# First w_in chunks issued early and a new timetable for the first tile's mixer in a hybrid decoder layer

### What does this kernel compute?

```python
def _layer(x, ...):                                   # D_MODEL 1024, SEQ 2048, D_FF 2816
    xn = _rmsnorm(x, norm1_g)
    z = jnp.einsum('btd,de->bte', xn, w_in)           # 1792 columns
    xr, gr, q, k, v = jnp.split(z, IN_SPLITS, axis=-1)
    xc, new_conv = _causal_conv(xr, conv_buf, conv_w, conv_b)
    hs, h_last = _rglru(xc, h0, gate_a_w, gate_a_b, gate_x_w, gate_x_b, lru_lambda)
    rec = hs * jax.nn.gelu(gr)
    att, new_k, new_v = _prompt_attention(q, k, v, attn_sinks)   # window 128, 8 heads, 2 kv heads
    mix = jnp.concatenate([_rmsnorm(rec, rec_norm_g), _rmsnorm(att, attn_norm_g)], axis=-1)
    h = x + jnp.einsum('bte,ed->btd', mix, w_out)
    hn = _rmsnorm(h, norm2_g)
    ff = jax.nn.silu(hn @ w_gate) * (hn @ w_up)
    return h + ff @ w_down, new_k, new_v, new_conv, h_last
# _rglru: r, i = sigmoid(block_diag(x)); log_a = -8 r softplus(-lru_lambda)
#         h_t = exp(log_a) h_(t-1) + sqrt(-expm1(2 log_a)) i x
```

### What does the change do?

The first four chunks of w_in are issued at the head of GpSimd's program, and the other ten keep a place in the timetable in another order. The recurrence constants (DER) are computed in a task `derive` in the timetable instead of ahead of it. The sample's norm 1 moves from slot 4 to 22. The scaling of block 1 of the first tile's norm moves from ScalarE to VectorE. The starts of the other tasks of stage -1 are shifted by a slot or a few, and `STAGE_AT` gives slots to single steps of it. The entries of stages 0 to 2 are written anew with the same numbers.

```diff
--- before.py
+++ after.py
@@ -118,22 +118,59 @@
 NLOAD = 14
 
 NW = 9
+NWIN0 = 4
 UNITS = 68
 NSLOT = {-1: 52, 0: 68, 1: 68, 2: 68, 3: 68, 4: 14}
 RT = 1
 STEADY = {"kv": 0, "q": 1, "rg": (4, 16), "rstat": 31, "att": (10, 17, 20, 27, 32, 37, 42, 46), "tail": (34, 35, 45, 54),
           "wout": (39, 41, 51, 60), "n2": (53, 55, 57, 62), "n1": (29, 38, 48, 56), "xres": (12, 13, 14, 15)}
-STARTS = {-1: {"n1a": (0, 1, 2, 3), "sn": 4, "winl": (1, 1, 2, 2, 3, 3, 4, 4, 5, 5, 6, 6, 7, 7), "woutl": 8, "woutc": (17, 26, 27, 28, 30, 34, 35, 36), "lead": 28, "xstg": (10, 10, 10, 10),
-               "kv": 10, "q": 10, "rg": (8, 20), "rstat": 34, "att": (13, 15, 18, 19, 24, 26, 30, 32), "tail": (35, 36, 37, 38),
-               "wout": (40, 41, 42, 43), "n2": (42, 44, 45, 46), "n1": (26, 31, 36, 40), "kv+": 45, "q+": 46},
+STARTS = {-1: {"n1a": (0, 0, 2, 4), "derive": 4, "sn": 22, "winl": (0, 0, 1, 8, 9, 1, 9, 0, 0, 14), "woutl": 1,
+               "woutc": (15, 25, 28, 28, 30, 36, 38, 40), "lead": 29, "xstg": (14, 25, 10, 8), "kv": 13,
+               "q": 10, "rg": (9, 19), "rstat": 33, "att": (14, 15, 17, 19, 25, 26, 30, 32),
+               "tail": (35, 36, 37, 39), "wout": (40, 40, 41, 44), "n2": (41, 43, 44, 45),
+               "n1": (26, 31, 36, 40), "kv+": 45, "q+": 46},
           0: {"rg": (4, 18), "rstat": 33, "att": (10, 15, 20, 26, 34, 37, 40, 46), "tail": (36, 37, 45, 54),
-              "wout": (42, 44, 51, 59), "n2": (53, 55, 57, 61), "n1": (35, 41, 46, 52), "xres": (23, 24, 25, 38)},
-          1: {"kv": 0, "q": 1, "rg": (3, 18), "rstat": 33, "att": (8, 13, 20, 28, 35, 38, 42, 47), "tail": (36, 38, 46, 55),
-              "wout": (44, 46, 54, 61), "n2": (53, 55, 57, 63), "n1": (28, 38, 50, 56), "xres": (12, 13, 14, 15)},
-          2: STEADY}
+               "wout": (42, 44, 51, 59), "n2": (53, 55, 57, 61), "n1": (35, 41, 46, 52),
+               "xres": (23, 24, 25, 38)},
+          1: {"kv": 0, "q": 1, "rg": (3, 18), "rstat": 33, "att": (8, 13, 20, 28, 35, 38, 42, 47),
+               "tail": (36, 38, 46, 55), "wout": (44, 46, 54, 61), "n2": (53, 55, 57, 63),
+               "n1": (28, 38, 50, 56), "xres": (12, 13, 14, 15)},
+          2: {"kv": 0, "q": 1, "rg": (4, 16), "rstat": 31, "att": (10, 17, 20, 27, 32, 37, 42, 46),
+               "tail": (34, 35, 45, 54), "wout": (39, 41, 51, 60), "n2": (53, 55, 57, 62),
+               "n1": (29, 38, 48, 56), "xres": (12, 13, 14, 15)}}
 SMP_SLOT = (*range(2, 27), 30, 31, 32, 36, 37)
 N2S_SLOT = 38
-STAGE_AT = {}
+STAGE_AT = {(-1, "att", 0, 0): (1, 1, 2, 3, 5, 5, 6),
+            (-1, "att", 0, 1): (0, 0, 2, 4, 6, 6, 7),
+            (-1, "att", 0, 2): (0, 1, 1, 3, 5, 5, 6),
+            (-1, "att", 0, 3): (0, 1, 2, 3, 3, 5, 7),
+            (-1, "att", 0, 4): (1, 2, 2, 4, 4, 7, 8),
+            (-1, "att", 0, 5): (1, 2, 4, 5, 7, 7, 9),
+            (-1, "att", 0, 7): (0, 1, 2, 4, 4, 5, 7),
+            (-1, "kv", 0): (1, 2, 2, 5, 5),
+            (-1, "norm", "n1", 0, 0): (1, 2, 2, 2, 2),
+            (-1, "norm", "n1", 0, 1): (2, 2, 3, 3, 5),
+            (-1, "norm", "n1", 0, 2): (0, 1, 2, 5, 7),
+            (-1, "norm", "n1", 0, 3): (0, 1, 1, 5, 5),
+            (-1, "norm", "n1", 1, 0): (0, 2, 2, 3, 3),
+            (-1, "norm", "n1", 1, 1): (1, 2, 6, 6, 6),
+            (-1, "norm", "n1", 1, 2): (1, 1, 3, 4, 8),
+            (-1, "norm", "n1", 1, 3): (1, 1, 3, 3, 5),
+            (-1, "norm", "n2", 0, 0): (1, 1, 1, 3, 3),
+            (-1, "norm", "n2", 0, 1): (1, 2, 2, 3, 4),
+            (-1, "norm", "n2", 0, 2): (0, 1, 2, 4, 4),
+            (-1, "norm", "n2", 0, 3): (0, 1, 1, 4, 5),
+            (-1, "rg", 0, 0): (0, 1, 2, 3, 3, 4, 5, 6, 7, 8, 9, 9, 11, 12, 13),
+            (-1, "rg", 0, 2): (0, 1, 2, 3, 4, 5, 5, 7, 8, 9, 10, 11, 12, 13, 14),
+            (-1, "rstat", 0): (0, 1, 4),
+            (-1, "tail", 0, 0): (0, 2, 3, 4, 5),
+            (-1, "tail", 0, 1): (1, 1, 3, 3, 4),
+            (-1, "tail", 0, 2): (0, 1, 2, 3, 4),
+            (-1, "tail", 0, 3): (1, 2, 3, 4, 5),
+            (-1, "wout", 0, 0): (0, 1),
+            (-1, "wout", 0, 1): (1, 1),
+            (-1, "wout", 0, 2): (0, 1),
+            (-1, "wout", 0, 3): (0, 1)}
 
 
 def timetable(t):
@@ -167,9 +204,10 @@
         at = STARTS[t]
         for s in range(4):
             task(at["n1a"][s], 5, "norm", "n1", 0, s)
+        task(at["derive"], 3, "derive")
         task(at["sn"], 5, "norm", "sn", 0, 0)
-        for n in range(14):
-            task(at["winl"][n], 1, "winl", n)
+        for n in range(NWIN0, 14):
+            task(at["winl"][n - NWIN0], 1, "winl", n)
         task(at["woutl"], 1, "woutl")
         for k in range(8):
             task(at["woutc"][k], 1, "woutc", k)
@@ -339,7 +377,7 @@
 
     def scaled_on_act(kind, u, s):
 
-        return kind == "n1" and (u > 0 or s % 2 == 1)
+        return kind == "n1" and (u > 0 or s == 3)
 
     def scaled(kind, u, s):
 
@@ -932,13 +970,17 @@
                     r = slice(g * 64, (g + 1) * 64)
                     e.copy(ATTS[r], by_head(MB.of(("s_pv",)))[r, :, g, :]).then_inc(*done("s_atts", g))
 
-        act.wait_ge(*after("der0"))
-        act.wait_ge(*after("l_cols"))
-        e.activation(DER[:, 20:24], COLS[:, 28:32], AF.Exp, scale=-1.0).then_inc(*done("der_e"))
-        act.wait_ge(*after("der_e"))
-        e.activation(DER[:, 24:28], DER[:, 20:24], AF.Ln, bias=1.0, scale=1.0).then_inc(*done("der_l"))
-        act.wait_ge(*after("der"))
-        walk(e, {"norm": norm, "kv": kv, "q": q, "rg": rg, "att": att, "tail": tail, "ffn": ffn, "sffn": sffn, "smp": smp})
+        def derive(k):
+            if k == 0:
+                act.wait_ge(*after("der0"))
+                act.wait_ge(*after("l_cols"))
+                e.activation(DER[:, 20:24], COLS[:, 28:32], AF.Exp, scale=-1.0).then_inc(*done("der_e"))
+                act.wait_ge(*after("der_e"))
+                e.activation(DER[:, 24:28], DER[:, 20:24], AF.Ln, bias=1.0, scale=1.0).then_inc(*done("der_l"))
+            if k == 2:
+                act.wait_ge(*after("der"))
+
+        walk(e, {"derive": derive, "norm": norm, "kv": kv, "q": q, "rg": rg, "att": att, "tail": tail, "ffn": ffn, "sffn": sffn, "smp": smp})
 
 
     def dve_program(e):
@@ -1214,12 +1256,16 @@
         dve.wait_ge(*after("l_cols"))
         e.tensor_scalar(NSINK[:, 0:8], COLS[:, 48:56], -1.0, None, ALU.mult).then_inc(*done("nsink"))
         e.tensor_scalar(DER[:, 0:8], COLS[:, 20:28], 0.5, None, ALU.mult).then_inc(*done("der0"))
-        dve.wait_ge(*after("der_l"))
-        e.tensor_scalar(DER[:, 8:12], DER[:, 24:28], -4.0, None, ALU.mult).then_inc(*done("der_c", 0))
-        e.tensor_scalar(DER[:, 12:16], DER[:, 24:28], -8.0, None, ALU.mult).then_inc(*done("der_c", 1))
-        e.memset(DER[:, 18:19], 0.25).then_inc(*done("der"))
-        dve.wait_ge(*after("der"))
-        walk(e, {"norm": norm, "woutc": woutc, "kv": kv, "rg": rg, "rstat": rstat, "att": att, "tail": tail, "wout": wout, "ffn": ffn, "adds": adds, "sffn": sffn, "sfin": sfin, "smp": smp})
+
+        def derive(k):
+            if k == 1:
+                dve.wait_ge(*after("der_l"))
+                e.tensor_scalar(DER[:, 8:12], DER[:, 24:28], -4.0, None, ALU.mult).then_inc(*done("der_c", 0))
+                e.tensor_scalar(DER[:, 12:16], DER[:, 24:28], -8.0, None, ALU.mult).then_inc(*done("der_c", 1))
+                e.memset(DER[:, 18:19], 0.25).then_inc(*done("der"))
+                dve.wait_ge(*after("der"))
+
+        walk(e, {"derive": derive, "norm": norm, "woutc": woutc, "kv": kv, "rg": rg, "rstat": rstat, "att": att, "tail": tail, "wout": wout, "ffn": ffn, "adds": adds, "sffn": sffn, "sfin": sfin, "smp": smp})
 
 
     def pool_program(e):
@@ -1331,6 +1377,8 @@
         e.memset(KT[:, 0:128], 0.0).then_inc(*done("kvinit"))
         e.memset(VTOK[:, 7, :, 0:64], 0.0).then_inc(*done("kvinit"))
         e.memset(VTOK[:, :, :, 64:65], 1.0).then_inc(*done("kvinit"))
+        for n in range(NWIN0):
+            winl(0, n)
         pool.wait_ge(*after("pw", 1))
         walk(e, {"winl": winl, "norm": norm, "rg": rg, "rstat": rstat, "att": att, "tail": tail, "smp": smp, "lead": lead, "ffn": ffn})
 
```

### What does the profiler show before the change?

How to read it: one execution, slowest core, us unless ns; L and a number is a source line. 1 busy time by engine, 2 the same in 40 slices (tenths; PEclk the granted TensorE clock), 3 DMA queues, 4 the chain that set the end, 5 groups by cost and what they waited for, 6 DMA issues and landing times.

```text
span 821.7 us, 14903 instructions; the slowest of 8 cores (813.6 to 821.7 us)
## 1 busy us (share of the span) xinstructions
PE 733.4 (89%) x4661; PEld 369.3 (45%) x4746; DVE 450.0 (55%) x884; ACT 368.8 (45%) x663; POOL 200.4 (24%) x391
## 2 busy tenths in 40 slices
PE   1976399988989899999898999999889999999993
PEld 1433255545434454545455455544444444444441
DVE  2478762759347563476466563485555654633433
ACT  4387644483526352366555361455734433210102
POOL 5243621233244332124152131113030011100001
PEclk9987599999899999999999999999999999999997
DMA  7953832894968997399657675465733334745532
GB/s 160 180 201 99 156 111 40 155 155 61 209 119 167 164 207 154 79 241 268 166 128 177 165 188 128 129 206 182 188 97 116 111 96 140 257 135 170 149 111 102
DMA packets 61341, 124.69 MB, mean 152 GB/s; under 512 B 7648, under 2 KB 11136, under 8 KB 61104
## 3 DMA queue, kind: packets, MB, share of 16 engines
q1 hardware_dynamic: 44144, 93.97, 37.1%
q0 software_dynamic: 17120, 29.76, 24.9%
HBM read 127.48 MB, written 28.12 MB: 189 GB/s over the span
## 4 chain that ended last, share of the span: by engine, by line
PE 72%; ACT 8%; issue 7%; DVE 7%; POOL 3%; DMA 0%; DVEq 0%; ACTq 0%; POOLq 0%; SPq 0%
PE FB L601 31%; PE FB L630 15%; PE MB L461 7%; PE MB L570 6%; PE FB L461 2%; ACT P L838 2%; DVE XC L1006 1%; PE MB L453 1%; PE FB L619 1%; PE MB L540 1%; ACT L827 1%; DVE MB L1038 1%; PE MB L581 1%; PE FB L570 1%; ACT TR L827 1%
## 5 line engine op out<-in xcount | busy, mean ns | idle before, releaser
L601 PE MATMUL FB<-XT,WF 128*128 128x512 bf16 x1369 | 316.0, 379 | 3.2 <-issue 0.8
L601 PEld LDWEIGHTS FB<-XT,WF 128*128 128x128 bf16 x1408 | 134.2, 98 | 158.6 <-issue 6.2
L630 PE MATMUL FB<-WF,FFT 128*128 128x512 bf16 x638 | 153.7, 387 | 3.7 <-DVE RES L1101 2.1
L870 ACT ACTIVATE TH<-FB 128x512 f32<-128x512 f32 x88 | 52.6, 597 | 164.6 <-PE FB L601 164.0
L1092 DVE SCALAR_TENSOR_TENSOR TH<-TH,FB 128x512 f32<-128x512 f32 x88 | 60.3, 685 | 120.2 <-PE FB L601 119.2
L1306 POOL DMA_DIRECT2D WF<-w_ffn x102 | 57.1, 564 | 196.8 <-PE FB L601 56.3
L630 PEld LDWEIGHTS FB<-WF,FFT 128*128 128x128 bf16 x660 | 62.8, 99 | 75.0 <-issue 10.9
L461 PE MATMUL MB<-XT,WIN 128*128 128x512 bf16 x317 | 76.4, 383 | 0.6
L1101 DVE TENSOR_TENSOR RES<-FB,RES 128x512 f32<-128x512 f32 x64 | 42.3, 690 | 56.5 <-PE FB L630 45.0
L1231 POOL TENSOR_SCALAR SM<-SM 128x1 f32<-128x1 f32 (+1 forms) x68 | 16.2, 238 | 231.4 <-ACT JUNK L760 217.8
L1094 DVE SCALAR_TENSOR_TENSOR FFT<-FB,TH 128x512 bf16<-128x512 f32 x88 | 60.9, 692 | 9.4
(11 more groups left out here) (250 smaller groups left out, 904.7 us busy)
## 6 DMA issues: line engine op xcount, KB each, us to landing
WF<-wf_scr SPq DMA_DIRECT2D x162, 256.0 KB, 3.0
WF<-w_ffn POOLq DMA_DIRECT2D x94, 256.0 KB, 6.0
wf_scr<-WF SPq DMA_DIRECT2D x64, 256.0 KB, 7.1
RES<-xp SPq DMA_DIRECT2D x16, 512.0 KB, 8.0
y_p<-RES SPq DMA_DIRECT2D x16, 512.0 KB, 5.0
XSTG<-xp SPq DMA_DIRECT2D x9, 512.0 KB, 8.7
RES<-w_out SPq DMA_DIRECT2D x8, 512.0 KB, 8.0
WIN<-w_in POOLq DMA_DIRECT2D x14, 256.0 KB, 10.6
```

The source lines that it names most:

```text
L601: ins = e.matmul(FB[ib][:, :], w, XT2[:, c, :], start=(c == 0), stop=(c == 7))
L630: ins = e.matmul(FB[s][:, :], FFT[:, fl * 512 + s * 128:fl * 512 + (s + 1) * 128], w, start=(fl == 0), stop=(fl == HF - 1))
L870: e.activation(TH[:, f % 2, :], FB[2 * fl % 4][:, :], AF.Tanh, scale=0.5).then_inc(*done("th", t, f))
```

### How long did it take before?

| | |
|---|---|
| time, median of 3 runs | 822.46 us |
| the profiled execution's own time | 823.2 us |
| its span, slowest core (all cores 813.6 to 821.7) | 821.7 us |
| PE busy | 733.4 us, 89% |
| DVE / ACT / POOL busy | 450.0 / 368.8 / 200.4 us |
| chain that ended last | PE 72%, ACT 8%, issue 7%, DVE 7%, POOL 3% |

### What did the forecast say?

It took the first tile's mixer, about the first 100 us without FFN beside it, as the bound, TensorE being nearly always busy afterwards. 822.5 - 3 (front) - 2.5 (timetable) = 817 us, range 810.5 to 823.0.

### What happened to the run time?

The edit cost 1.6% of the run time.

The changed kernel took 836.44 us in the median of 6 runs (834.52 to 841.37); the kernel before, with three more runs beside these, 824.58 us (822.26 to 848.71). The ratio on record is 1.0158, with the 95% interval 1.0105 to 1.021: slower, where 817 us and faster was forecast. Whether it is 2% slower the interval leaves open.

What follows compares the result with a forecast made beforehand.

Steps and rivals of the forecast that it cites:

- The last norm is late by order, not by work.: Fourth block's norm before TensorE's first projection at 23.66 us: square done by 16.3 us, power began only at 18.27, behind GpSimd's chunk issues.
- 4.8 us off at the front, 2 us given back to traffic.: Before the projections: 1.9 us off for the power, about 2 square, 0.9 sample; 2 back for chunks beside x; net 3.
- The price of 2 us: Front: 2 us given back because four chunks load beside x's four blocks, with DMA share 0.79 after 10 us.
- four chunks at the head: Front: four w_in chunks issued first, counted on with block 1's scaling and the sample's norm moved for 4.8 us in all.
- The reordered timetable is worth 2.5 us.: Mixer behind the projections, a relay among ScalarE, VectorE and GpSimd: swinging load lets reordering find 2.5 us, limited by VectorE above 80%.
- Busy shares of 3 us in 10 on TensorE: Mixer: TensorE busy 5.51 of 10 us in 60 to 70 us, only 3.23 in 80 to 90; read as room for reordering.
- What the mixer ends earlier comes off the end.: After the first 100 us or so TensorE is nearly always busy, so an earlier mixer end shortens the run almost whole.
- The stated way to 825 us: Strongest opposing case: x lands some 4 us later, eating the front's gain, plus 3 us; slower by over 0.2% had 0.14.
- Its further 3 us from an in-order wait: In the case for 825 us: one in-order wait in the new timetable costs 3 us more.

### Why was the prediction wrong?

The main cause of the measured 836.44 us is a lowered TensorE clock on some cores, and not the work that the change moved. In every execution of that series two or four cores of one die stood at a mean granted clock of 0.93, against 0.96 to 0.97 elsewhere. In the profile it was 0.81 in 140 to 180 us against 1.00 on an undisturbed core of the same execution; the two cores took 832.9 and 834.1 us, where the other six average 816.8 us. The same code took 822.62 us in a later series of 12 runs, with a ratio to the kernel before of 1.0001 (0.9967 to 1.0034). So the change itself is worth nothing that these runs can measure. The lower clock comes without the changed code too: three runs of the kernel before beside the first series took 826.44, 842.75 and 848.71 us (their clocks are not on record), and in later series the kernel before had pairs of cores at 0.92 to 0.94 itself, with 832.75, 841.0 and 849.24 us. Why every execution of the changed kernel had it in the first series, and whether the new order helped to bring it on there, stays open.

That explains why the measured time is longer. It does not save the forecast of 817 us, since the kernel at the undisturbed clock is not faster: 817 us would be a ratio of 0.993, below the interval. Point by point:

- **"The last norm is late by order, not by work."** Right. In the old kernel, with four w_in chunks and the mask moved from between GpSimd's last power computations to behind them and nothing else changed, the power computation of the last block's norm began at 16.78 us instead of 18.49 on the same core, the projections at 21.9 instead of 23.5 us, and the time fell by 0.17% (ratio 0.9983, 0.997 to 0.9996).
- **"4.8 us off at the front, 2 us given back to traffic."** This step failed. The traffic took all of it. Loads of x landed up to 14.2 us after issue instead of 9.1, ScalarE's last square moved from 15.21 to 17.70 us, and the projections started at 24.1 us instead of 23.5 when the changed kernel ran again at the undisturbed clock. The price of 2 us was a guess from a DMA share of 0.79 in the stretch after 10 us; what counted was that the blocks of x were themselves waited for in that stretch. With the new timetable kept and no chunk issued before the power computations of the first two blocks, x landed within 9.1 us and the projections started at 20.9 us. That is 2.6 us off, not 4.8: the last square came 2.6 us earlier, at 12.60 us, but two chunks still stood ahead of its power. The forecast had also read "four chunks at the head" as four early chunks. The new timetable put six more in slots 0 and 1, so ten chunks, the gate weights and the mask were issued by 8.6 us, ahead of the first power at 8.67 us. But fewer would do: with two chunks and the gate weights early x took 14.1 us too.
- **"The reordered timetable is worth 2.5 us."** This failed too. From the first projection to the first FFN matmul it took 108.0 us with the old timetable and 108.2 with the new. With the four chunks early in the old timetable it took 108.4 us, with most chunks late in the new one 108.5. With no chunk before the powers of the first two blocks, so that the projections began at 20.9 us, the new timetable even needed 110.8 us: the scaling of the first w_out block stood early in VectorE's order, and the loads of w_out now came later, so it waited 1.94 us for its data. Moving that one task from slot 15 to 19 brought it back to 108.4 us. Busy shares of 3 us in 10 on TensorE were read as room for reordering. The new order left the distance as long as it was, which fits a chain of dependent steps among ScalarE, VectorE and GpSimd; which link sets its length no run here shows.
- **"What the mixer ends earlier comes off the end."** Right as far as it was tried: with the four chunks and the mask moved behind the powers in the old kernel the FFN started 1.4 us earlier and about 1.4 us came off the time. With the w_out scaling moved as well as the chunks in the new one, the FFN started 1.8 us earlier and the ratio was 0.9984 (0.9966 to 1.0002), about 1.3 us.
- **The stated way to 825 us** had the right mechanism, x landing about 4 us later (5 us were measured), and took the front's gain away, as it happened. Its further 3 us from an in-order wait did not come in the changed kernel, where the scaling of w_out came later and the loads of w_out sooner. It deserved the larger chance. That 836.44 us lies on its side is luck, since the clock made that number.

The Trainium skill states in "DMA: Bandwidth & Descriptors", section "Issuing engines are not separate DMA queues", that transfers started by different engines run on the same 16 DMA engines and interleave. The trace agrees: chunks issued by GpSimd moved the landing of x, issued by SyncE between 1.07 and 3.9 us and so in part before them, from 9.1 to 14.2 us.

The Trainium skill's page "TensorE: Matmul & The Clock Gate", Part 1, tells of a peak-current limiter that takes a whole die to 13/16 of the clock. The measured 0.81 is that number (13/16 is 0.8125). The die as a whole does not fit the profiled execution: in 140 to 180 us cores 0 and 1 stood at 1.00 and cores 2 and 3 of the same die at 0.81. Here the measurement decides: in this execution it went by pairs, while in another of the same series all four cores of the die had a mean of 0.93.

### What carries over to other kernels?

Before bringing a load forward, look at what is waited for in the stretch that it moves into: if the first work of the program already waits for its own input, what is issued beside that input can cost all that it gains, as here. Hold weights back until the input has landed, and put transfers behind the small computations on the engine that issues them. In an in-order timetable a task that waits for a late transfer belongs behind those that don't. And look at every core's span and clock first: a difference that sits on two of eight cores that run the same code is laid to the change only when it comes back in another series.

### What did the runs show of the hardware?

- Cores of one die can be at different granted clocks: in 140 to 180 us 0.81 on two cores and 1.00 on the other two, in 220 to 260 us 0.78 and 0.96. One matmul took 437 ns there against 379 on a core of the other die. By 300 to 340 us core 2 was back at 1.00.
- Three transfers issued at 1.8 to 3.9 us, two w_in chunks and the gate weights, lengthened the landing of the x blocks as much (14.1 us, two more chunks being issued from 13.99 us on) as twelve transfers issued by 8.6 us (14.2 us).
